# Token rows of a mixture-of-experts stage moved by indirect DMA, and the embedding products placed in the routing stage

## The chip, the cores and the metric

One core of a Trainium2 chip runs the whole program in one launch. The metric is device time in microseconds (us) from start to end of that launch. A core has TensorE (PE in the profile; its weight loads are PEld), VectorE (DVE), ScalarE (ACT), GpSimd (POOL) and SyncE (SP), each with an instruction stream of its own, and 16 DMA engines. The streams meet only at semaphores.

## What is computed

A trunk of two layers on 512 tokens of width 1024, all in fp32. Layer 0 ends in a dense SwiGLU; layer 1 in eight experts, of which each token uses two. Then each layer adds a gated product of a per-layer input embedding p.

```python
def moe_swiglu(h, w_router, w_gate, w_up, w_down):
    logits = (h @ w_router).astype(jnp.float32)
    top_val, top_idx = lax.top_k(logits, TOP_K)          # 2 of 8
    top_w = jax.nn.softmax(top_val, axis=-1)
    combine = jnp.sum(jax.nn.one_hot(top_idx, N_EXPERTS) * top_w[..., None], axis=-2)
    y = jnp.zeros_like(h)
    for e in range(N_EXPERTS):
        y = y + combine[..., e:e + 1] * swiglu(h, w_gate[e], w_up[e], w_down[e])
    return y
...
        x = x + moe_swiglu(rmsnorm(x, ffn_norm[i]), w_router[j], w_exp_gate[j], w_exp_up[j], w_exp_down[j])
        g = jax.nn.sigmoid(rmsnorm(x, ple_norm[i]) @ w_ple_gate[i])
        x = x + g * (p[i] @ w_ple_proj[i])
```

The widths are 1024 (D), 1408 (F_EXP, 11 blocks of 128) per expert, and 256 for p.

## The kernel before

x and h stand transposed in SBUF: 128 partitions, 8 feature blocks (KC), 512 tokens (T) as columns. Everywhere but in the experts a matrix product is made of three fp32r matmuls of 128x512 per block (`product`, L745 to L747): high and low parts of the weights (`w_hi`, `w_lo`, which ACT and POOL make from `w_raw`) by high and low parts of h. In the experts the weights stay fp32; each source matmul is two records in the trace.

**Routing.** `first_units((6,), EXPERTS)` makes the logits. They are turned, DVE's `routing` finds the two largest per token, ACT makes the softmax share with an Exp, and 14 matmuls (L1223, L1226; 28 records) count how many tokens of each expert come before each token: its rank, the slot that it has in that expert's list of CAP = 160. `turn_h` meanwhile transposes h_hi and h_lo so that tokens are partitions (32 and 32 transposes); ACT and DVE copy them back over h_hi and h_lo. `tops` holds by how much the fullest expert exceeds each multiple of 160; every engine loads it and runs a round of all experts if it is positive. Here one round runs, of four that are tested.

**One expert.** DVE's `select` compares ranks with the numbers 0 to 159, which gives a 0/1 matrix `sel` (512 tokens x 160 slots). PE's `gather` multiplies h by it (64 matmuls of 128x160, L1151) into banks 6 and 7, from where ACT and DVE copy to `hg`. Then 11 times `gate_and_up` (two units of 8 source matmuls, 16 records each, L1100) and 8 times `down` (11 source matmuls, 22 records). `turn_selection` transposes `sel` and broadcasts the combine weights (`slot_w`), by which DVE scales the down outputs. `turn_outputs` transposes the outputs in two halves, and `scatter(m)` (three fp32r matmuls of 128x512, L1181) spreads them over the tokens, one feature block at a time, to be added to x by DVE (L2142). Scatters and the second half of the turned outputs of expert e stand between the gate and up units of expert e + 1, and the gather for e + 1 stands between up and down of e. After the last expert its eight scatters follow alone.

**Weights of experts** come through a ring of six slots (`ring_a`, `ring_b`), one DMA of 512 KB (gate, up) or 704 KB (down) per unit, which SP issues as soon as PE is done with the unit that held the slot.

**After the experts** every engine leaves its rounds (`moe_done`), ACT squares x block by block, DVE adds, `norm_total` sums over partitions, ACT takes the root, and DVE makes the next h. Between, PE makes the embedding products `pp` of layer 1 (48 matmuls of 128x512). `first_units((2, 3))` then starts the gated embedding product, whose first two weight units SP loads after the experts.

```python
def gathered_expert(first=False, last=False):            # PE
    for f in range(FB):
        gate_and_up(f)
        if f == 0 and not first:
            turn_outputs(1)
        if 1 <= f <= KC and not first:
            scatter(f - 1)
        if f == FB - 2:
            turn_selection()
    if not last:
        gather()
    for m in range(KC - 2):
        down(m)
```

## Time and profile before

| what | us |
|---|---|
| median of 3 runs (lowest, highest) | 2401.89 (2400.51, 2402.85) |
| the profiled execution's own time | 2403.88 |
| span of its trace | 2402.0 |
| PE busy, share of the span | 2230.6 (93%) |
| weight loads of PE | 1844.1 (77%) |
| DVE busy | 865.3 (36%) |
| ACT busy | 728.3 (30%) |
| POOL busy | 516.7 (22%) |
| mean DMA rate | 108 GB/s |

The mean granted clock of PE is 0.964 of full speed. Busy shares are means over stages that differ: the experts of layer 1 take from about 1593 to 2289 us of the span, and there PE and DMA are both much busier than the mean, and ACT and POOL hardly at all. The profiled execution is 2 us above the median of the runs, its span 0.1 us above.

### The profile page before, as it was taken

How to read it: one execution, taken by the hardware profiler on the slowest of the kernel's cores; microseconds unless marked ns; L12 is line 12 of the kernel's file. 1: busy time of each engine (PE TensorE's matmuls, PEld its weight loads, DVE VectorE, ACT ScalarE, POOL GpSimd, SP SyncE). 2: the span in 40 equal slices, each digit the busy share in tenths (PEclk: the TensorE clock that was granted, in tenths of full speed). 3: DMA queues.
4: the chain of work that ended last, by engine and by line, in shares of the span. 5: the costliest groups of instructions: out<-in, count | busy, mean ns of one | idle time of the engine just before them, and what ended most of it. 6: DMA issues, size and time to landing. Idle time of an engine off the chain costs nothing.

```text
span 2402.0 us, 31454 instructions
## 1 busy us (share of the span) xinstructions
PE 2230.6 (93%) x11558; PEld 1844.1 (77%) x11559; DVE 865.3 (36%) x1696; ACT 728.3 (30%) x1170; POOL 516.7 (22%) x217
## 2 busy tenths in 40 slices
PE   5999899997999998699999999789999999999967
PEld 3766467876888886576655787579999999999955
DVE  7554532264221245635453225511212112121154
ACT  4433433335532323433443333300100000000044
POOL 2312123442444442232211344200000000000011
PEclk8999999998999999899999999879999999999988
DMA  4311113332332331221111233147766676766702
GB/s 102 80 53 42 35 53 88 97 96 61 96 105 87 96 109 58 64 79 53 44 42 44 71 96 88 45 139 204 212 188 192 197 200 192 199 192 197 214 22 67
DMA packets 507758, 258.24 MB, mean 108 GB/s; under 512 B 21526, under 2 KB 504342, under 8 KB 507682
## 3 DMA queue, kind: packets, MB, share of 16 engines
q1 hardware_dynamic: 507618, 257.20, 38.2%
q8 instruction: 48, 0.79, 0.1%
q14 instruction: 28, 0.23, 0.0%
q0 software_dynamic: 64, 0.02, 0.0%
HBM read 255.07 MB, written 2.10 MB: 107 GB/s over the span
## 4 chain that ended last, share of the span: by engine, by line
PE 51%; issue 38%; DVE 6%; ACT 3%; POOL 1%; DMA 0%; DVEq 0%; ACTq 0%; POOLq 0%; SPq 0%
PE ps L745 14%; PE ps L747 14%; PE ps L746 14%; PE ps L820 3%; PE ps L795 3%; PE ps L807 2%; POOL w_lo L677 1%; DVE rstd L1762 1%; ACT w_hi L1324 1%; DVE tmp L2209 1%; DMA x_tok<-in_x_dram 0%; DVE tmp L1775 0%; PE ps L884 0%; PE ps L784 0%; DVE q_m L1792 0%
## 5 line engine op out<-in xcount | busy, mean ns | idle before, releaser
L677 POOL TENSOR_TENSOR w_lo<-w_raw,w_hi 128x1024 fp32r<-128x1024 f32 (+3 forms) x211 | 515.2, 2442 | 1854.0 <-ACT w_hi L1324 1854.0
L745 PE MATMUL ps<-h_hi,w_hi 128*128 128x512 f32 x1240 | 516.9, 417 | 61.4 <-DVE h_lo L1772 26.0
L746 PE MATMUL ps<-h_lo,w_hi 128*128 128x512 f32 x1240 | 492.3, 397 | 0.0
L747 PE MATMUL ps<-h_hi,w_lo 128*128 128x512 f32 x1240 | 492.1, 397 | 0.0
L1324 ACT ACTIVATE w_hi<-w_raw 128x1024 fp32r<-128x1024 f32 (+1 forms) x211 | 242.3, 1150 | 566.1 <-PE ps L747 566.0
L745 PEld LDWEIGHTS ps<-h_hi,w_hi 128*128 128x128 f32 x1240 | 240.2, 194 | 129.8 <-issue 64.7
L1100 PE MATMUL ps<-hg,ring_a 128*128 128x160 f32 x2048 | 290.7, 301 | 0.9 <-DVE hg L2137 0.9
L1100 PEld LDWEIGHTS ps<-hg,ring_a 128*128 128x128 f32 x2048 | 285.6, 191 | 4.3 <-issue 1.1
L747 PEld LDWEIGHTS ps<-h_hi,w_lo 128*128 128x128 f32 x1240 | 238.1, 192 | 52.2
L746 PEld LDWEIGHTS ps<-h_lo,w_hi 128*128 128x128 f32 x1240 | 239.2, 193 | 49.5 <-issue 5.7
L1606 ACT ACTIVATE silu<-ps 128x160 f32<-128x160 f32 x88 | 26.7, 303 | 393.8 <-PE ps L1100 393.8
L2114 DVE TENSOR_TENSOR ga<-silu,ps 128x160 f32<-128x160 f32 x88 | 28.3, 321 | 325.2 <-PE ps L1100 325.2
L1100 PE MATMUL ps<-hg,ring_b 128*128 128x160 f32 x768 | 108.2, 299 | 0.0
L1100 PEld LDWEIGHTS ps<-hg,ring_b 128*128 128x128 f32 x768 | 106.7, 190 | 1.9
L1100 PE MATMUL ps<-ga,ring_b 128*128 128x160 f32 x704 | 98.6, 300 | 0.5 <-DVE ga L2114 0.5
L1100 PE MATMUL ps<-ga,ring_a 128*128 128x160 f32 x704 | 96.9, 299 | 0.0
L1100 PEld LDWEIGHTS ps<-ga,ring_b 128*128 128x128 f32 x704 | 96.1, 190 | 0.7 <-DVE ga L2114 0.7
L1758 DVE TENSOR_TENSOR rstd<-rstd,sq 128x512 f32<-128x512 f32 x56 | 81.4, 1454 | 40.9 <-ACT sq L1330 39.3
L1100 PEld LDWEIGHTS ps<-ga,ring_a 128*128 128x128 f32 x704 | 96.1, 190 | 0.0
L1828 DVE COPY pt<-ps 128x384 f32<-128x384 f32 x64 | 27.0, 422 | 169.9 <-PE ps L807 169.9
L807 PEld LDWEIGHTS ps<-const,probs 128*128 128x128 f32 x320 | 39.8, 142 | 58.7 <-issue 51.5
L2056 DVE TENSOR_TENSOR tmp<-sg,ps 128x512 f32<-128x512 f32 x30 | 18.8, 683 | 167.4 <-PE ps L747 167.4
(262 smaller groups left out, 2914.3 us busy)
## 6 DMA issues: line engine op xcount, KB each, us to landing
w_raw<-in_w_in_dram SPq DMA_DIRECT2D x92, 512.0 KB, 3.7
ring_a<-in_w_exp_gate_dram SPq DMA_DIRECT2D x64, 512.0 KB, 3.9
ring_a<-in_w_exp_up_dram SPq DMA_DIRECT2D x64, 512.0 KB, 4.3
ring_b<-in_w_exp_down_dram SPq DMA_DIRECT2D x32, 704.0 KB, 5.9
ring_a<-in_w_exp_down_dram SPq DMA_DIRECT2D x32, 704.0 KB, 5.5
ring_b<-in_w_exp_gate_dram SPq DMA_DIRECT2D x24, 512.0 KB, 4.1
ring_b<-in_w_exp_up_dram SPq DMA_DIRECT2D x24, 512.0 KB, 4.4
w_raw<-in_w_ffn_gate_dram SPq DMA_DIRECT2D x22, 512.0 KB, 3.8
```

Source lines behind the costliest of these rows:

```text
L677: nc.gpsimd.tensor_tensor(w_lo[:, s, 0:n * width], w_raw[:, s, 0:n * width], w_hi[:, s, 0:n * width].bitcast(F32), ALU.subtract).then_inc( ...
L745: nc.tensor.matmul(dst, wh, hi[:, k, :], start=(first and i == 0), stop=False)
L746: nc.tensor.matmul(dst, wh, lo[:, k, :], start=False, stop=False)
L747: matmul = nc.tensor.matmul(dst, wl, hi[:, k, :], start=False, stop=(last and i == n - 1))
L795: last = nc.tensor.matmul(ps[:, bank, c:c + n], q(h)[:, qb * P:(qb + 1) * P], k(h)[:, 0:n], start=True, stop=True)
L807: last = nc.tensor.transpose(ps[:, 4 + kb % 2, (qb - kb) * P:(qb - kb + 1) * P], probs[:, h % 2, at_col:at_col + P], ident)
L820: last = nc.tensor.matmul(ps[h % 2 * HD:(h % 2 + 1) * HD, 6, kb * P:T], v(h, kb), pt[:, o:o + n], start=(kb == 0), stop=(kb == TB - 1), sk ...
L1100: last = nc.tensor.matmul(ps[:, bank, 0:CAP], ring[slot][:, k * P:(k + 1) * P], acts[:, k, :], start=(k == 0), stop=(k == chunks - 1))
L1324: A(w_hi[:, s, 0:n], w_raw[:, s, 0:n], ACT.Copy).then_inc(hi_done, t.hi_done.inc())
L1758: V.tensor_tensor(rstd[:], rstd[:], sq[:, s, :], ALU.add).then_inc(sum_ready, t.sum_ready.inc())
L1828: V.tensor_copy(pt[:, o:o + n], ps[:, 5, 0:n]).then_inc(pt_odd, t.pt_odd.inc())
L2114: V.tensor_tensor(ga[:, f, :], silu[:, f % 2, :], ps[:, (2 * f + 1) % UNIT_BANKS, 0:CAP], ALU.mult)\
```

## The change

Rows of h and of the experts' outputs go through two tensors in HBM, `h_rows` (512 x 1024) and `y_rows` (8 x 160 rows of 1024).

- Routing: norm leaves an unsplit `h_full`; `turn_h` transposes that (32 transposes), ACT copies all of it to `h_tok`, SP stores it in eight DMAs. The embedding products of layer 1 (`embed`) stand behind, and ACT copies them to `pp` and splits two `w_ple_gate` units ahead, before its Exp.
- Per round: DVE makes `sel` of all eight experts at once; PE's `pick_tokens` multiplies it by the token numbers, split in two digits (8 small matmuls per expert); DVE's `take_idx` makes integer lists `idx`. `destinations` finds for every token its two rows in `y_rows` and its two shares.
- Per expert: POOL issues two indirect DMAs (128 and 32 rows of 4 KB) for the next expert's h rows, PE's `turn_rows` transposes them (16 transposes), and POOL stores the turned outputs with two DMAs. `select`, `turn_selection`, `gather`, `scatter`, `slot_w` and the adds to x are gone from the experts.
- At the end: POOL waits for the stores, issues eight indirect DMAs of 128 rows of 4 KB; ACT scales, DVE combines, PE transposes, DVE adds to x; ACT squares 128 tokens at a time and DVE reduces. The embedding products no longer stand there.

PE's stream from the logits to the first gather, before (const is the identity or ones; `route` holds the masks of which tokens use which expert):

```order
3019 L1213 MATMUL ps<-const,tmp 128x8 x4
3020 L1083 MATMUL ps<-const,h_hi 128x128 x32
3021 L1089 MATMUL ps<-const,h_lo 128x128 x32
3022 L1223 MATMUL ps<-route,const 128x8 x10
3023 L1226 MATMUL ps<-route,const 128x8 x4
3024 L259 UNCONDITIONAL_BRANCH
3025 L259 ISA
3026 L1236 TENSOR_LOAD tops
```

and after, from the turned logits on (48 matmuls of `p_hi` and `p_lo` stand where the dots are):

```order
3019 L1161 MATMUL ps<-const,h_full 128x128 x16
3020 L1276 MATMUL ps<-const,tmp 128x8 x4
3021 L1161 MATMUL ps<-const,h_full 128x128 x16
...
3069 L822 MATMUL ps<-p_hi,w_lo 128x512
3070 L1288 MATMUL ps<-route,const 128x8 x10
3071 L1291 MATMUL ps<-route,const 128x8 x4
...
3077 L1229 MATMUL ps<-token,sel 128x2 x4
3078 L1232 MATMUL ps<-token,sel 32x2 x4
```

The embedding products now stand ahead of the rank count, and token picks where the gather of 160 columns stood.

PE's stream at the turn from up to down of the first expert, before (the last two rows of the gather) and then after:

```order
3095 L1151 MATMUL ps<-sel,h_hi 128x160 x4
3096 L1151 MATMUL ps<-sel,h_lo 128x160 x4
3097 L1120 REGISTER_ALU
3098 L1100 MATMUL ps<-ga,ring_b 128x160 x22
3099 L1098 REGISTER_ALU
3100 L1100 MATMUL ps<-ga,ring_a 128x160 x22
```

```order
3145 L1182 MATMUL ps<-hg,ring_a 128x160 x16
3146 L1239 REGISTER_ALU
3147 L1245 MATMUL ps<-const,rows_in 128x128
3148 L1246 MATMUL ps<-const,rest_in 128x32
...
3163 L1202 REGISTER_ALU
3164 L1182 MATMUL ps<-ga,ring_b 128x160 x22
3165 L1180 REGISTER_ALU
```

Eight pairs of short transposes stand where 64 matmuls of 160 columns stood.

POOL's stream at the end of the round after the change (before, POOL had nothing there):

```order
111 L766 DMA y_rows<-rows_out 128x1024
112 L767 DMA y_rows<-rest_out 32x1024
113 L766 DMA y_rows<-rows_out 128x1024
114 L767 DMA y_rows<-rest_out 32x1024
115 L782 DMA first_tok<-y_rows,dest 128x1024
116 L782 DMA second_tok<-y_rows,dest 128x1024
```

The last expert's stores and the eight indirect reads that follow them are new between the last down product and the next norm.

```diff
+        for n in range(2):
+            load(cols(a["w_ple_gate"][l], KC, n * P), KC, P)
+        for half in range(2):
+            for b in range(TB):
+                sp.wait_ge(htok_ready, t.htok_ready.next())
+                sp.dma_start(h_rows[b * P:(b + 1) * P, half * T:(half + 1) * T], h_tok[:, b, half * T:(half + 1) * T])\
+                    .then_inc(h_stored, 16)
...
+    ahead = l % 2
+    with turns(sp, KC // 2 - ahead, {loads: 2}) as m:
         for s in range(2):
-            load(cols(a["w_ple_gate"][l], KC, m * 2 * P + s * P), KC, P)
+            load(cols(a["w_ple_gate"][l], KC, (m + ahead) * 2 * P + s * P), KC, P)
...
+        split_lo(KC, P), split_lo(KC, P)
+        pool.wait_ge(h_stored, 16 * 2 * TB)
+        pool.wait_ge(tops_ready, t.tops_ready.next())
...
+                def gather_rows(e):
+                    for rows_to, picked in ((rows_in, idx), (rest_in, idx_rest)):
+                        pool.indirect_dma_start(rows_to[:], None, h_rows[:, :], bass.IndirectOffsetOnAxis(ap=picked[:, e:e + 1], axis=0))\
+                            .then_inc(rows_landed, 16)
+                def store_rows(e):
+                    pool.wait_ge(yhi_ready, t.yhi_ready.next(2))
+                    pool.wait_ge(ylo_ready, t.ylo_ready.next(2))
+                    pool.dma_start(y_rows[e * CAP:e * CAP + P, :], rows_out[:]).then_inc(y_stored, 16)
+                    pool.dma_start(y_rows[e * CAP + P:(e + 1) * CAP, :], rest_out[:]).then_inc(y_stored, 16)
+                    t.y_stored.add(32)
+                pool.wait_ge(idx_ready, t.idx_ready.next())
+                gather_rows(0)
+                pool.wait_ge(idx_ready, t.idx_ready.next())
+                for e in range(EXPERTS):
+                    pool.wait_ge(gathered, t.gathered.next(KC // 2))
+                    if e + 1 < EXPERTS:
+                        gather_rows(e + 1)
+                    store_rows(e)
+                pool.wait_ge(dest_ready, t.dest_ready.next())
+                pool.wait_ge(y_stored, t.y_stored.now())
+                for b in range(TB):
+                    for n, rows_to in enumerate((first_tok, second_tok)):
+                        pool.indirect_dma_start(rows_to[:, b, :], None, y_rows[:, :], bass.IndirectOffsetOnAxis(ap=dest[:, n, b:b + 1], axis=0))\
+                            .then_inc((tok_landed0, tok_landed1, tok_landed2, tok_landed3)[b], 16)
...
+    def turn_h(half, banks):
+        for b in range(TB):
+            if half and b == TB - 1:
+                pe.wait_ge(htok_ready, t.htok_ready.now() + 1)
             for k in range(KC // 2):
-                last = nc.tensor.transpose(ps[:, bank, k * P:(k + 1) * P],
...
+                last = nc.tensor.transpose(ps[:, banks[b], k * P:(k + 1) * P],
+                                           h_full[:, half * (KC // 2) + k, b * P:(b + 1) * P], ident)
+            last.then_inc(hf_turned, t.hf_turned.inc())
+    def embed(half):
+        s = next_unit()
+        for n in range(4):
+            block = half * 4 + n
+            bank = PP_BANKS[l % 2][block]
+            if bank in PP_BANKS[l % 2][:block]:
+                pe.wait_ge(pp_ready, t.pp_ready.now() + PP_BANKS[l % 2].index(bank) + 1)
+            last = product(ps[:, bank, :], s, [(c * 4 * P + n * P, c) for c in range(2)], p_hi, p_lo)
+        last.then_inc(unit_done, t.unit_done.inc())
...
+    def pick_tokens():
+        for e in range(EXPERTS):
+            pe.wait_ge(sel_ready, t.sel_ready.next())
+            bank = 5 if e else 4
+            for b in range(TB):
+                nc.tensor.matmul(ps[:, bank, 2 * e:2 * e + 2], sel[:, e % 2, b, 0:P], token[:, b, :],
+                                 start=(b == 0), stop=(b == TB - 1))
+            for b in range(TB):
+                last = nc.tensor.matmul(ps[0:REST, bank, 32 + 2 * e:34 + 2 * e], sel[:, e % 2, b, P:CAP], token[:, b, :],
+                                        start=(b == 0), stop=(b == TB - 1))
+            last.then_inc(idx_done, t.idx_done.inc())
...
+    def turn_rows():
+        pe.wait_ge(rows_landed, t.rows_landed.next(32))
+        pe.wait_ge(idx_ready, t.idx_ready.now())
+        pe.wait_ge(yhi_ready, t.yhi_ready.now())
+        pe.wait_ge(ylo_ready, t.ylo_ready.now())
         for pair in range(KC // 2):
+            for k in (2 * pair, 2 * pair + 1):
+                nc.tensor.transpose(ps[:, 4 + pair, k % 2 * CAP:k % 2 * CAP + P], rows_in[:, k * P:(k + 1) * P], ident)
+                last = nc.tensor.transpose(ps[:, 4 + pair, k % 2 * CAP + P:(k % 2 + 1) * CAP], rest_in[:, k * P:(k + 1) * P],
+                                           ident[0:REST, 0:REST])
+            last.then_inc(gathered, t.gathered.inc())
...
             gate_and_up(f)
             if f == 0 and not first:
                 turn_outputs(1)
-            if 1 <= f <= KC and not first:
...
         if not last:
-            gather()
+            turn_rows()
...
+        turn_h(0, (0, 1, 2, 3))
...
+        turn_h(1, (4, 7, 6, 0))
+        pe.wait_ge(htok_ready, t.htok_ready.next(2 * TB))
+        embed(0), embed(1)
         pe.wait_ge(logits_taken, t.logits_taken.next())
-        turn_h()
...
+        pe.wait_ge(pp_ready, t.pp_ready.next(KC))
...
+                pick_tokens()
+                turn_rows()
                 gathered_expert(first=True)
                 with turns(pe, EXPERTS - 2, per_expert):
                     gathered_expert()
                 gathered_expert(last=True)
                 turn_outputs(1)
-                for m in range(KC):
-                    scatter(m)
+                for b in range(TB):
+                    pe.wait_ge(z_ready, t.z_ready.next())
+                    for half in range(2):
+                        for k in range(KC // 2):
+                            last = nc.tensor.transpose(ps[:, 2 * b + half, k * P:(k + 1) * P],
+                                                       first_tok[:, b, (half * (KC // 2) + k) * P:(half * (KC // 2) + k + 1) * P], ident)
+                        last.then_inc(z_turned, t.z_turned.inc())
...
-    pe.wait_ge(plo_ready, t.plo_ready.now())
...
+        embed(0), embed(1)
...
+        norm_total(0)
...
+    def take_h(half, banks):
+        for b in range(TB):
+            act.wait_ge(hf_turned, t.hf_turned.next())
+            A(h_tok[:, b, half * T:(half + 1) * T], ps[:, banks[b], :], ACT.Copy).then_inc(htok_ready, t.htok_ready.inc())
...
+        take_h(0, (0, 1, 2, 3))
+        act.wait_ge(logits_taken, t.logits_taken.next())
+        take_h(1, (4, 7, 6, 0))
+        for half in range(2):
+            split_hi()
+            act.wait_ge(unit_done, t.unit_done.next())
+            for n in range(half * 4, half * 4 + 4):
+                embedded(n, PP_BANKS[1][n])
...
+                for b in range(TB):
+                    landed_b = (t.tok_landed0, t.tok_landed1, t.tok_landed2, t.tok_landed3)[b]
+                    act.wait_ge(landed_b.sem, landed_b.next(32))
+                    A(first_tok[:, b, :], first_tok[:, b, :], ACT.Copy, scale=share[:, 0, b:b + 1]).then_inc(z_scaled, t.z_scaled.inc())
+                for b in range(TB):
+                    act.wait_ge(tokens_added, t.tokens_added.next())
+                    act.wait_ge(sum_part, t.sum_part.now())
+                    A(sq[:].rearrange("p s t -> p (s t)").rearrange("p (k n) -> p k n", k=KC), x[:, :, b * P:(b + 1) * P], ACT.Square)\
+                        .then_inc(sq_part, t.sq_part.inc())
+                    t.sum_part.add()
...
+    V.tensor_tensor(route[:, 3], route[:, 4], route[:, 7], ALU.add).then_inc(mask_ready, t.mask_ready.inc())
...
-    dve.wait_ge(htok_turned, t.htok_turned.next(4 * TB))
...
+def destinations():
...
+        V.reduce_sum(dest_f[:, n, :], route[:, n], mybir.AxisListType.X)
...
+        V.tensor_tensor(share[:, n, :].unsqueeze(2), within[:, n, :].unsqueeze(2), route[:, 10, :, n:n + 1], ALU.mult)
+    V.tensor_copy(dest[:], dest_f[:]).then_inc(dest_ready, t.dest_ready.inc())
...
-        V.tensor_copy(comb_e[:], comb_tab[:, :, bass.ds(e, 1)])
...
         for b in range(TB):
-            last = V.tensor_scalar(sel[:, b, 0:CAP], const[:, K_SLOTS:K_SLOTS + CAP], rank_e[:, b, :], None, ALU.is_equal)
...
+            last = V.tensor_scalar(sel[:, e % 2, b, :], const[:, K_SLOTS:K_SLOTS + CAP], rank_tab[:, b, e:e + 1], None, ALU.is_equal)
+        last.then_inc(sel_ready, t.sel_ready.inc())
+    def take_idx(e0, e1):
+        dve.wait_ge(idx_done, t.idx_done.next(e1 - e0))
...
+            last = V.scalar_tensor_tensor(out=out_to[:, e0:e1].unsqueeze(2), in0=part[:, :, 0:1], scalar=32.0,
+                                          in1=idx_low[0:n, 0:e1 - e0, :], op0=ALU.mult, op1=ALU.add)
...
+        last.then_inc(idx_ready, t.idx_ready.inc())
...
+        V.tensor_copy(y_t[:, m, :], ps[:, (2 * FB + m) % UNIT_BANKS, 0:CAP]).then_inc(y_taken, t.y_taken.inc())
...
+    def add_tokens(b):
+        for half in range(2):
+            dve.wait_ge(z_turned, t.z_turned.next())
+            part = x[:, half * (KC // 2):(half + 1) * (KC // 2), b * P:(b + 1) * P]
+            last = V.tensor_tensor(part, part, ps[:, 2 * b + half, :].rearrange("p (k n) -> p k n", k=KC // 2), ALU.add)
+        last.then_inc(tokens_added, t.tokens_added.inc())
...
+                select(0), select(1)
+                take_idx(0, 1)
+                for e in range(2, EXPERTS):
+                    dve.wait_ge(idx_done, t.idx_done.now() + e - 2)
+                    select(e)
+                take_idx(1, EXPERTS)
+                destinations()
+                take_rows()
...
+                t.y_stored.add(32)
+                for b in range(TB):
+                    landed_b = (t.tok_landed0, t.tok_landed1, t.tok_landed2, t.tok_landed3)[b]
+                    dve.wait_ge(landed_b.sem, landed_b.next(32))
+                    dve.wait_ge(z_scaled, t.z_scaled.next())
+                    V.scalar_tensor_tensor(out=first_tok[:, b, :], in0=second_tok[:, b, :], scalar=share[:, 1, b:b + 1],
+                                           in1=first_tok[:, b, :], op0=ALU.mult, op1=ALU.add).then_inc(z_ready, t.z_ready.inc())
+                    if b:
+                        add_tokens(b - 1)
+                add_tokens(TB - 1)
+                for b in range(TB):
+                    dve.wait_ge(sq_part, t.sq_part.next())
+                    V.reduce_sum(rstd[:, b * P:(b + 1) * P], sq[:].rearrange("p s t -> p (s t)").rearrange("p (k n) -> p n k", k=KC),
+                                 mybir.AxisListType.X).then_inc(sum_part, t.sum_part.inc())
+                dve.wait_ge(sum_part, t.sum_part.now())
```

## Rows read from the trace of the kernel before

**Rows 1.** Windows of core 0: us, busy per engine (x records), PEclk, DMA share, GB/s
```profile
600.00:800.00 200.00, 200.00 (x884) 165.68 (x883) 44.58 (x34) 80.58 (x76) 86.65 (x35) 1.00 0.33 97
1600.00:1800.00 200.00, 200.00 (x1479) 198.27 (x1478) 35.26 (x101) 16.67 (x44) 0.00 (x0) 1.00 0.73 205
```
**Rows 2.** Timeline of PE, first expert's end: start, us, operation, count
```profile
1639.28 0.60 PE L1161 MATMUL ps<-const,sel 128*128 128x128 f32 x4
...
1640.15 1.25 PE L1168 MATMUL ps<-sel,comb_e 128*128 128x160 f32 x8
1641.24 4.51 PE L1100 MATMUL ps<-hg,ring_a 128*128 128x160 f32 x32
1645.48 0.68 PE L1151 MATMUL ps<-sel,h_hi 128*128 128x160 f32 x4
...
1652.70 6.18 PE L1100 MATMUL ps<-ga,ring_b 128*128 128x160 f32 x44
```
**Rows 3.** Timeline of PE, gate and up units of the second expert
```profile
1682.74 4.51 PE L1100 MATMUL ps<-hg,ring_a 128*128 128x160 f32 x32
1686.98 0.50 PE L1181 MATMUL ps<-sel_t,y_hi 128*128 128x512 f32 x1
...
1687.78 4.51 PE L1100 MATMUL ps<-hg,ring_b 128*128 128x160 f32 x32
```
**Rows 4.** Timeline of PE, routing stage; in brackets idle before, and its releaser
```profile
1568.82 4.43 PE L1223 MATMUL ps<-route,const 128*128 128x8 f32 x20 [7.82 <-DVE h_lo L1961]
...
1578.43 1.14 PE L1151 MATMUL ps<-sel,h_hi 128*128 128x160 f32 x4 [3.47 <-DVE sel L2109]
...
1593.24 11.43 PE L1100 MATMUL ps<-hg,ring_a 128*128 128x160 f32 x64 [0.86 <-DVE hg L2137]
```
**Rows 5.** Timeline of DVE, routing stage
```profile
1561.84 0.17 DVE L1943 TENSOR_SCALAR route<-route 128x4 f32<-128x4 f32 x1 [6.33 <-ACT route L1649]
...
1575.50 0.32 DVE L1973 TENSOR_SCALAR tops<-gate 1x1 int32<-1x1 f32 x4
```
**Rows 6.** Timeline of PE, from the last down units to the gated product
```profile
2282.36 6.14 PE L1100 MATMUL ps<-ga,ring_b 128*128 128x160 f32 x44
...
2303.77 0.77 PE L745 MATMUL ps<-p_hi,w_hi 128*128 128x512 f32 x1 [5.97 <-issue]
...
2324.13 0.47 PE L745 MATMUL ps<-h_hi,w_hi 128*128 128x512 f32 x1 [3.85 <-POOL w_lo L677]
```
**Rows 7.** Timeline of DVE, end of the rounds and start of the next norm
```profile
2302.43 0.06 DVE L2197 MEMSET gate<- 128x1 f32 x1 [3.57 <-issue]
...
2316.61 1.42 DVE L1775 SCALAR_TENSOR_TENSOR tmp<-x,gains,rstd 128x512 f32<-128x512 f32 x2
```
**Rows 8.** Groups by line, 1500 to 2402 us: busy, mean ns, idle before
```profile
L2142 DVE TENSOR_TENSOR x<-x,ps 128x512 f32<-128x512 f32 x64 | 43.9, 687 | 17.5 <-PE ps L1181 17.4
L2106 DVE TENSOR_SCALAR sel<-const,rank_e 128x160 fp32r<-128x160 f32 x32 | 7.5, 299 | 0.3
L1324 ACT ACTIVATE w_hi<-w_raw 128x1024 fp32r<-128x1024 f32 x14 | 14.8, 1056 | 26.5 <-PE ps L747 26.4
```
**Rows 9.** DMA issues, whole span: KB each, median us to landing
```profile
ring_a<-in_w_exp_gate_dram SPq DMA_DIRECT2D x64, 512.0 KB, 3.9
...
x_tok<-in_x_dram SPq DMA_DIRECT2D x1, 2048.0 KB, 11.5
...
k_all<-scan POOLq DMA_DIRECT2D x2, 12.0 KB, 4.1
```
**Rows 10.** Windows again: DMA rates at the start, in the experts, PE clock after them
```profile
8.00:10.00 2.00, 0.00 (x0) 0.00 (x0) 1.85 (x5) 0.00 (x0) 0.00 (x0) 1.00 1.03 422
...
1610.00:1615.00 5.00, 5.00 (x39) 5.00 (x38) 0.32 (x1) 0.30 (x1) 0.00 (x0) 1.00 0.88 251
...
1639.00:1645.00 6.00, 6.00 (x48) 6.00 (x47) 1.97 (x9) 1.38 (x3) 0.00 (x0) 1.00 1.17 322
...
2304.00:2308.00 4.00, 4.00 (x10) 0.50 0.00 0
```

438 lines of the change are left out of this document (203 added, 235 removed).

## The prediction

> **What bounds the kernel now.** I read the windows first. From 1600 to 1800 us PE is busy for all of the 200 us at full clock, while DVE has 35, ACT 17 and POOL 0 [rows 1]; this holds for the whole stretch of the experts, which begins with the first gate unit at 1593.24 [rows 4] and ends with the last down unit at 2282.36 + 6.14 = 2288.50 [rows 6]. That is 695.3 us, 29% of the span, and in it the time is the sum of what PE issues. Next comes the timeline of PE, for what one step of an expert costs from its start to the start of the next (the printed durations overlap, so I use starts). Last come the timelines of the two ends of that stretch, routing and the way to the next norm: there PE waits for others (7.82 and 3.47 in [rows 4], 5.97 and 3.85 in [rows 6]), and the chain that runs over DVE, ACT and DMA counts, not PE's work.
>
> **Inside the experts.** Four steps of PE change.
> - Gather: 1645.48 to 1652.70, 7.22 us [rows 2]. Seven of the eight stand between up and down units: 7 x 7.22 = 50.5 us go.
> - Turned selection and broadcast weights: 1639.28 to 1641.24, 1.96 us [rows 2]; 8 x 1.96 = 15.7 go.
> - Scatter: 1686.98 to 1687.78, 0.80 us [rows 3]; 56 of the 64 stand in the experts: 44.8 go.
> - `turn_rows` comes in. Eight transposes take 1639.28 to 1640.15, 0.109 each [rows 2]; 16 of them 1.74, seven times 12.2.
>
> The sum is -50.5 - 15.7 - 44.8 + 12.2 = -98.8 us; the stretch becomes 596.5, 74.6 per expert. The y transposes, the 528 records of products and the copies of DVE and ACT stay in kind. DVE's new copy of y has the size of the multiplication that it replaces. A down product needs the last `ga`, for which the gather was cover; `turn_rows` with 1.74 us still covers a silu and a multiplication of some 0.3 us each.
>
> This holds only if rows and weights arrive. The rows: POOL issues the reads for expert e + 1 behind the stores of e - 1, which wait for the second half of the turned outputs, early in expert e; they are needed when its 22 gate and up units end, 22 x 2.12 = 47 us after its start, some 41 us after the issue. Against that stand 1.31 MB (160 rows of 4 KB in and out), which at 322 GB/s [rows 10] is 4.1 us, plus the 4.1 of a small DMA from POOL [rows 9]. The cover is five times what it must be. The weights: a unit takes 2.12 us (32 records, two units, from 1682.74 to 1686.98 [rows 3]), and its 512 KB every 2.12 us is 247 GB/s; in the first expert, which has no scatters, DMA did 251 with PE busy throughout, and 322 in a burst [rows 10]. With the rows the mean is (17.3 + 1.3) MB / 74.6 us = 250 GB/s. A slot's load is issued five units ahead, 10.6 us, and lands after 3.9 [rows 9], which leaves 6.7 us. I take no stall, and bound it by the whole 4.1 us of row traffic once per expert: 0 to 8 x 4.1 = 33 us.
>
> **Routing.** Before, PE was done with 64 transposes 7.82 us ahead of 1568.82, when the rank count began; it waited for DVE's copies [rows 4]. Those copies go, and 32 of the transposes (3.5 us at 0.109). Added are 48 embedding matmuls: 0.226 us each at full clock (200 us / 884) [rows 1], 0.40 at the half clock that they met before (10 in 4 us at 0.50) [rows 10], so 10.8 to 19.2; I take 13, most of it at full clock, since PE no longer has the lull ahead of them. The first half of the transposes now fills PE's wait for the turned logits, about 2 us. The count then starts at 1561 - 3.5 - 2 + 13 = 1568.5, where it was. A second path must be looked at: ACT's Exp now stands behind eight copies of h, two weight splits of 1.06 [rows 8] and eight copies of pp, and DVE waits for it (it waited 6.33 before, until 1561.84 [rows 5]). After the last embedding product ACT still has one split, four copies and the Exp with its table, about 5 us, as long as the rank count of 28 records (3 us at full, 6.2 at half clock). So the two tie. SP's eight stores of h end well before. I put `tops` at 0, bounds -2 and +8.
>
> From `tops` to the first gate unit it was 1593.24 - 1575.50 = 17.7 us [rows 4, 5], most of it the first gather at half clock. Now: load and branch 0.9, `select(0)` 1.2 (four of 0.299 [rows 8]), eight picks of 0.22 (the rate of the rank count, 28 in 6.2) 1.8, `take_idx` 0.9, then seven more experts paced by PE's picks, 7 x 1.8 less what overlaps, 11; `take_idx` 1; then DVE's 17 short operations of `destinations`, 3.2, beside PE's `turn_rows` 3.5, and the hg copies, 1. That is 21, so +3; with picks at full clock -4, which is the other bound. The first rows have 11 us to land in, under DVE's selects. Sum of routing: **+3**, bounds -6 and +12.
>
> **After the experts.** Here a DMA round trip takes the place of eight scatters. Before, 2288.50 to the first gated product at 2324.13 is 35.6 us [rows 6]. Now, from the last down unit:
> - outputs turned and copied: 2.4;
> - two stores, 0.66 MB: two issues, 4.1 for a DMA of POOL [rows 9] and the bytes: to 8;
> - eight indirect reads, 4.19 MB with rows of 4 KB: x_tok came in such rows and DMA ran at 422 GB/s then [rows 9, 10], so 10 us and the latency of 4.1: the last pair is there at 22;
> - its scaling 1.06, combination 1.4, transposes 1.3, adds 2 x 0.687 [rows 8]: to 27;
> - the four squares share one buffer, so three of ACT's (1.06) and four of DVE's reductions (1.1 to 1.4, two widths of 512) alternate: 8.5, to 36;
> - leaving the rounds, 3.57 [rows 7]: to 40;
> - sum over partitions, root, reciprocal, first h: 8.7 (with 5 of it as before the 2316.61 of [rows 7]): to 49.
>
> The first product starts 13 us later after the last down unit than before, and its 48 products then run at the pace of h, which before was ahead of them, 1 us more: **+14**. The embedding products that leave this stage were no cost there: they ran under the squares and the root; what goes is the 3.85 for POOL's w_lo. If the reads come at x_tok's whole rate, 2.1 MB in 11.5 us [rows 9], they take 23 and the stage +27; if two of the steps overlap better, +5.
>
> By the Trainium skill (DMA: Bandwidth & Descriptors, section on the anatomy of one DMA on the gpsimd path) a DMA of this kind costs a fixed 2.0 us plus bytes at 436 GB/s. An estimate from that page makes the two DMA terms 5 us shorter and the result 2315; no row here has a large DMA from POOL.
>
> **Sum.** -98.8 + 3 + 14 = -81.8. Against the profiled execution, 2403.9, that gives 2322; it was 2 above the median, to which I refer the forecast: 2401.9 - 81.8 = 2320 us.
>
> **Rivals.**
> - A, as summed, 2303 to 2335: chance 0.60.
> - B, the weight ring runs dry. Rows of 4 KB share the 16 DMA engines with weight packets of 512 B, and the burst of 704 KB loads already runs at 322 GB/s [rows 10]. At 4.1 us in seven experts: 2320 + 29 = 2349. For it: the margin is 6.7 us; against: PE did not wait once at 251 and 322. Chance 0.15.
> - C, the end is cheaper, because each of the two latencies of 4.1 is half of that and the squares overlap with the adds, 17 us less in all: 2303. Chance 0.10.
> - D, DVE's selects keep POOL from writing the first gather's descriptors. `select` takes 0.299 for 160 columns [rows 8], which is fast for its size. If the gather goes out only behind the last select, its rows land 6 us after that, and routing grows by 5: 2325. Chance 0.09. The Trainium skill (SBUF — State Buffer, "Who interferes with whom") has this rule: a tensor_scalar in its two-port mode locks GpSimd out of the port that writes descriptors.
> - E, slower than before: POOL makes indirect descriptors so slowly that rows come late for every expert. Up to 41 us from issue they are free; each us beyond counts seven times. At 41 + 82 / 7 = 53 us the gain is gone, at 58 the time is 2320 + 7 x 17 = 2439. For it: 12 KB took 4.1 us from POOL [rows 9]; against: that is latency, not rate. Chance 0.05.
> - B and the slow end of the tail and routing cannot meet 82 us; some unseen stall that just balances: 0.01.
>
> **Numbers.** Faster by over 0.2% (what a measurement of this kernel can tell from no change, 5 us): 0.60 + 0.15 + 0.10 + 0.09 = 0.94; the same 0.01; slower 0.05. The range takes A and D whole, half of C and nearly all of B's cases up to its full price: 2303 to 2348, holding some 0.8.
>
> **What would show it.** PE's windows in the experts should stay full at clock 1.00, with experts 74.6 us apart; a gap ahead of a product on the ring, released by DMA, is B. A wait of `turn_rows` for its rows in the first expert only is D, in every expert E. The first gate unit should come near 1596, the last down unit near 2193, and the first gated product 49 us behind that. If the clock stays at half through the embedding products, routing is at its upper bound. The forecast fails most easily in the tail, which rests on DMAs of a kind that the trace hardly has.

## The result, and the profile after

| | before | after |
|---|---|---|
| median, us | 2401.97 (2400.51 to 2402.85) | 2348.28 (2347.13 to 2350.84, 4 runs) |
| ratio | | 0.978, 95% interval 0.976 to 0.980 |
| profiled execution: span, its own time, us | 2402.0, 2403.9 | 2345.3, 2347.13 |

Forecast were 2320 us and 2303 to 2348. The kernel is 53.7 us faster, not 81.8, and the time lies 0.3 us above the range. The spans differ by 56.7 us, by landmarks in both timelines:

| stretch | before | after | difference | forecast |
|---|---|---|---|---|
| start to the reciprocal ahead of the routing | 1531.69 | 1539.09 | +7.4 | 0 |
| reciprocal to the first gate unit | 61.55 | 57.84 | -3.7 | +3 |
| first gate unit to the end of the last down unit | 695.3 | 618.9 | -76.4 | -98.8 |
| last down unit to the first gated product | 35.6 | 52.2 | +16.6 | +13 |
| the rest | 77.9 | 77.3 | -0.6 | +1 |

The reciprocal is DVE's, in the norm ahead of the routing. Its line before, then the four landmarks after; those of before that are missing here stand in [rows 4] and [rows 6]:
```profile
1531.69 3.35 DVE L1762 RECIPROCAL rstd<-rstd 128x512 f32<-128x512 f32 x1 [3.02 <-ACT rstd L1335]
```
```profile
1539.09 3.35 DVE L1859 RECIPROCAL rstd<-rstd 128x512 f32<-128x512 f32 x1 [3.02 <-ACT rstd L1402]
...
1596.93 3.30 PE L1182 MATMUL ps<-hg,ring_a 128*128 128x160 f32 x11 [0.86 <-DVE hg L2253]
...
2209.68 6.14 PE L1182 MATMUL ps<-ga,ring_b 128*128 128x160 f32 x44
...
2267.99 0.77 PE L820 MATMUL ps<-h_hi,w_hi 128*128 128x512 f32 x1 [7.84 <-DVE h_lo L1869]
```

Windows of the kernel after, columns as in [rows 1]; the second and third are two experts in a row, the last two lie at the start of the later one:
```profile
1600.00:1800.00 200.00, 200.00 (x1448) 197.01 (x1448) 20.02 (x56) 13.85 (x40) 6.03 (x8) 0.99 0.88 238
...
1646.48:1723.46 76.98, 76.98 (x562) 75.52 (x561) 8.38 (x23) 5.41 (x15) 3.01 (x4) 1.00 0.91 243
1723.46:1802.03 78.57, 78.57 (x563) 77.04 (x561) 8.42 (x23) 5.41 (x15) 3.02 (x4) 0.98 0.88 237
...
1725.00:1727.00 2.00, 2.00 (x11) 1.24 (x10) 0.49 (x1) 0.44 (x1) 0.00 (x0) 0.90 1.21 289
1727.00:1729.00 2.00, 2.00 (x8) 2.00 (x8) 0.49 (x1) 0.00 (x0) 0.00 (x0) 0.50 1.21 294
```
PE is still busy throughout and never waits for weights, with DMA at 0.88 to 0.91 instead of 0.73. But an expert takes 76.98 or 78.57 us, not 74.6, and the longer one has 2 to 4 us at half clock behind its transposes. Of the seven sets of transposes that stand in the experts, three have such a stretch behind them. The timeline of PE at those transposes, against [rows 2]:
```profile
1646.48 0.27 PE L1245 MATMUL ps<-const,rows_in 128*128 128x128 f32 x1
1646.68 0.24 PE L1246 MATMUL ps<-const,rest_in 32*128 32x32 f32 x1
1646.86 0.33 PE L1245 MATMUL ps<-const,rows_in 128*128 128x128 f32 x1
1647.11 0.24 PE L1246 MATMUL ps<-const,rest_in 32*128 32x32 f32 x1
...
1649.88 6.25 PE L1182 MATMUL ps<-ga,ring_b 128*128 128x160 f32 x44
```
From 1646.48 to 1649.88 the sixteen take 3.40 us; a pair takes 0.43 where two of the 0.109 of [rows 2] would take 0.22. A change of columns alone shows no such cost: `turn_outputs` goes from operands of 128*128 to 128*32, and four of each take 0.44 and 0.43 us from start to start (L1216 at 1825.05, L1219 at 1825.49, the next product at 1825.92).

The routing, which answers to [rows 4] and [rows 5]; the last embedding product begins at 1571.49:
```profile
1571.49 0.39 PE L822 MATMUL ps<-p_hi,w_lo 128*128 128x512 f32 x1
1571.72 2.29 PE L1288 MATMUL ps<-route,const 128*128 128x8 f32 x20
...
1579.88 1.02 PE L1229 MATMUL ps<-token,sel 128*128 128x2 f32 x4 [4.97 <-DVE sel L2214]
...
1590.85 0.45 PE L1245 MATMUL ps<-const,rows_in 128*128 128x128 f32 x1 [1.27 <-DMA rest_in<-h_rows,idx_rest]
```
The rank count ended at 1574.9, but DVE waited until 1576.54, for ACT, which after the last embedding product had one split, four copies of pp, a table load of 1.28 us and the Exp to do; `tops` follows:
```profile
1576.54 0.17 DVE L2044 TENSOR_SCALAR route<-route 128x4 f32<-128x4 f32 x1 [14.21 <-ACT route L1725]
...
1577.66 0.32 DVE L2060 TENSOR_SCALAR tops<-gate 1x1 int32<-1x1 f32 x4
```
POOL's first gather, under DVE's selects:
```profile
1582.14 1.54 POOL L760 DMA_INDIRECT rows_in<-h_rows,idx  x1 [6.67 <-DVE idx_rest L2225]
```
The end, on DVE, which answers to [rows 7]:
```profile
2240.57 2.58 DVE L2260 TENSOR_TENSOR x<-x,ps 128x512 f32<-128x512 f32 x4
2243.07 1.86 DVE L2316 TENSOR_REDUCE rstd<-sq 128x128 f32<-128x1024 f32 x1
2246.12 1.87 DVE L2316 TENSOR_REDUCE rstd<-sq 128x128 f32<-128x1024 f32 x1 [1.18 <-ACT sq L1746]
...
2257.96 0.06 DVE L2324 MEMSET gate<- 128x1 f32 x1 [3.52 <-issue]
```
The reductions take 1.86 us where I had 1.1 to 1.4, and the eight indirect reads keep POOL 1.24 us apart:
```profile
2223.07 0.99 POOL L782 DMA_INDIRECT first_tok<-y_rows,dest  x1 [3.21 <-DMA y_rows<-rest_out]
2224.37 0.96 POOL L782 DMA_INDIRECT second_tok<-y_rows,dest  x1 [0.30 <-issue]
```
The DMA engines are full meanwhile (the last two columns of a window are DMA share and GB/s):
```profile
2227.00:2229.00 2.00, 0.00 (x0) 0.00 (x0) 0.00 (x0) 0.00 (x0) 1.69 (x2) 0.50 0.95 322
...
2235.00:2237.00 2.00, 1.41 (x7) 1.42 (x8) 1.86 (x4) 1.15 (x1) 0.00 (x0) 0.50 1.01 410
```
Last, the 7.4 us that no step had, in the groups by line: before, then after.
```profile
L746 PE MATMUL ps<-a_lo,w_hi 128*128 128x512 f32 x176 | 68.5, 389 | 0.0
```
```profile
L821 PE MATMUL ps<-a_lo,w_hi 128*128 128x512 f32 x176 | 69.6, 395 | 0.0
```
All products whose moving tile lies in slab0 (with a_, o_ and m_: 3 x 432 = 1296) became 6 or 7 ns longer, most of them 395 instead of 389, and 1296 x 6 ns = 7.8 us; those with h_ stayed (397 and 398). The diff touches none of them, but it lays h_hi and h_lo, 32768 bytes as before, into a slab of their own with 32 bytes of slack, so slab0 to slab3 and all tiles behind them begin 32 bytes off their old places.

### The profile page after: what moved, and what is told of

The parts are those of the page before. It is cut to its first block, busy times and chain, and to the rows that moved or that the text cites. A ratio compares the mean times of both kernels' runs of the same rounds, so it can differ in the third digit from the quotient of the medians.

```text
span 2345.3 us, 29848 instructions
## 1 busy us (share of the span) xinstructions
PE 2155.7 (92%) x10918; PEld 1757.3 (75%) x10919; DVE 801.0 (34%) x1536; ACT 715.0 (30%) x1137; POOL 549.6 (23%) x257
## 4 chain that ended last, share of the span: by engine, by line
PE 81%; DVE 7%; issue 5%; ACT 4%; POOL 1%; DMA 1%; DVEq 0%; ACTq 0%; POOLq 0%; SPq 0%
PE ps L1182 25%; PE ps L820 15%; PE ps L822 15%; PE ps L821 15%; PE ps L896 3%; PE ps L871 3%; PE ps L883 2%; DVE rstd L1859 1%; POOL w_lo L719 1%; PE ps L1245 1%; DVE tmp L2333 1%; ACT w_hi L1391 1%; DVE tmp L1875 1%; PE ps L1246 1%; DMA x_tok<-in_x_dram 0%
## 5 line engine op out<-in xcount | busy, mean ns | idle before, releaser
L766 POOL DMA_DIRECT2D y_rows<-rows_out x8 | 4.8, 599 | 597.1 <-DVE rest_out L2247 597.1
L1182 PE MATMUL ps<-ga,ring_b 128*128 128x160 f32 x704 | 103.3, 309 | 0.5 <-DVE ga L2235 0.5
L1855 DVE TENSOR_TENSOR rstd<-rstd,sq 128x512 f32<-128x512 f32 x48 | 76.0, 1583 | 39.2 <-ACT sq L1397 38.8
```

The source lines that it names most:

```text
L1182: last = nc.tensor.matmul(ps[:, bank, 0:CAP], ring[slot][:, k * P:(k + 1) * P], acts[:, k, :], start=(k == 0), stop=(k == chunks - 1))
L1855: V.tensor_tensor(rstd[:], rstd[:], sq[:, s, :], ALU.add).then_inc(sum_ready, t.sum_ready.inc())
```

## The experiments

Times are medians of four runs (five for the kernel with all parts); the kernel before had 2397.6 to 2400.7 us beside them, 2402.0 beside the first result. They ran on three chips. The changed kernel was run again on one of them, beside double_rows, grouped_tail and best: 2352.61 us. It is the chip of slabs_back, rows_grouped, rest_full and embed_back too, and for these four 2352.61 is the nearer comparison than 2348.28. A line of dots in a fence stands for lines left out, and an edit is shown by its main lines.

### slabs_back: the addresses
```
-        def slab(name, nbytes):
+        def slab(name, nbytes, slack=8):
...
-            sb(name, [P, nbytes // 4 + 8])
+            sb(name, [P, nbytes // 4 + slack])
...
-        at_h = slab("slab_h", 32768)
+        at_h = slab("slab_h", 32768, 0)
```


> The changed kernel with one edit: the new slab for h_hi and h_lo is made without its 32 bytes of slack, so that slab0 to slab3 begin at the addresses that they had before the change (slab0 at a multiple of 1024 bytes and not 32 bytes behind one). Nothing else moves. Theory S, that a moving operand 32 bytes off slows the 128x512 products: those with o_hi, o_lo, m_hi, m_lo, a_hi, a_lo took 389 ns in the kernel before and 395 in the changed one, a pace of 0.2265 and 0.2333 us, and 3 x (176 + 128 + 128) = 1296 of them stand in the two layers; they go back to 389 ns, the first gate product of the experts comes about 7.5 us earlier, and the time falls from 2348 to about 2340.5 us. Rival W, that the 7.4 us ahead of the routing are wander of the clock near the start of this one execution, and the 395 ns an accident of the profile: the products stay at 395 ns and the time at 2348 us, within 1.5.

2344.09 us (2341.41 to 2347.48). Groups by line:
```profile
L821 PE MATMUL ps<-a_lo,w_hi 128*128 128x512 f32 x176 | 68.5, 389 | 0.0
```
Timeline of DVE:
```profile
1527.10 3.35 DVE L1859 RECIPROCAL rstd<-rstd 128x512 f32<-128x512 f32 x1 [2.30 <-ACT rstd L1402]
```
The products are back at 389 ns, and the reciprocal comes at 1527.10, 12 us earlier. The edit moves the tiles behind slab3 back as well, which slabs_64 below holds apart. Against 2348.28 the median is 4 us lower (the span 5.8), against the changed kernel on the same chip 8.5. What the first comparison lacks of 12: the experts took 3.0 us more, as four of seven have the low clock and the first is 1.0 slower, and what is behind them 3.1 more, which I did not take apart.

### before_shifted: the other direction
```
+        sb("shift", [P, 8])
         at0, at1, at2, at3 = slab("slab0", 65536), slab("slab1", 16384), slab("slab2", 17408), slab("slab3", 8192)
```


> The kernel before with one edit: a spare tile of 32 bytes ahead of slab0, so that slab0 to slab3 begin 32 bytes later and nothing else changes. It is the other direction of putting the slabs back, where the third reciprocal of layer 1 came at 1527.10 us instead of 1539.09 and the products with a_hi, a_lo, m_lo and o_lo took 389 ns instead of 395. Theory S (the start address of the moving operand): the products of slab0 go from 389 to 395 ns, the start of the experts comes 7 to 12 us later, and the time rises from 2401 to about 2409 us. Rival W (the changed kernel's other edits ahead of the routing, or wander): the products stay at 389 ns, the time within 2 us of 2401.

2409.61 us (2408.51 to 2411.09) against 2398.16, ratio 1.0046 (1.0029 to 1.0063); the products take 395 ns and the reciprocal comes at 1538.99:
```profile
1538.99 3.35 DVE L1763 RECIPROCAL rstd<-rstd 128x512 f32<-128x512 f32 x1 [3.02 <-ACT rstd L1336]
```
Theory S holds: 32 spare bytes cost 7 us up to the reciprocal and 7 to 15 in all by the interval.

### slabs_64: 32 bytes, or a large boundary
```
-        at_h = slab("slab_h", 32768)
-        at0, at1, at2, at3 = slab("slab0", 65536), slab("slab1", 16384), slab("slab2", 17408), slab("slab3", 8192)
+        at_h = slab("slab_h", 32768, 16)
+        at0, at1, at2, at3 = slab("slab0", 65536), slab("slab1", 16384), slab("slab2", 17408), slab("slab3", 8192, 0)
```


> The changed kernel with slab0 to slab3 64 bytes behind their addresses in the kernel before, where the changed kernel has them 32 bytes behind (slab_h has 64 bytes of slack, slab3 none); the tiles allocated behind slab3 (const, tmp, sq, rstd) stay at the changed kernel's addresses. Theory S64, that what slows the products is an operand that begins on an odd multiple of 32 bytes: the products with a_hi, a_lo, m_lo, o_lo take 389 ns, the third reciprocal of layer 1 comes between 1524 and 1533 us as in every kernel with slab0 on its old address (1531.7, 1527.1, 1532.6), and not between 1536 and 1542 as in every one 32 bytes off; the time is near 2344 us. Theory S1024, that slab0 has to begin on a large boundary (its old address is a multiple of 1024): 395 ns and 2348 to 2352 us. Theory C, that the tiles behind slab3 matter: also 395 ns or a late reciprocal, with 389 ns ruled out.

2346.42 us (2344.66 to 2351.03), reciprocal at 1533.66; a_lo and o_lo at 388 and 389 ns, m_lo at 391, a_hi at 392 to 394, o_hi and m_hi by w_lo at 393. Between 600 and 800 us, at full clock, PE made 881 matmuls, against 884 at the old addresses and 876 at 32 bytes off. In all ten profiles with slab0 32 bytes off the reciprocal comes between 1536.7 and 1541.2, in the five at the old addresses between 1524.1 and 1532.6; the means are 10.1 us apart. This one is nearer to the latter. S64 holds for somewhat more than half of the effect (5 of the 8 matmuls), and the tiles behind slab3, which stayed 32 bytes off here, are not needed for that part. What makes the rest, and the time, which five experts with a low clock hide, stays open.

### rows_grouped and rest_full: what a row transpose costs
```
+                    for k in range(KC):
+                        nc.tensor.transpose(ps[:, 4 + k // 2, k % 2 * CAP:k % 2 * CAP + P], rows_in[:, k * P:(k + 1) * P], ident)
                     for pair in range(KC // 2):
                         for k in (2 * pair, 2 * pair + 1):
-                            nc.tensor.transpose(ps[:, 4 + pair, k % 2 * CAP:k % 2 * CAP + P], rows_in[:, k * P:(k + 1) * P], ident)
...
```


> The changed kernel with the 16 row transposes of an expert in another order: first the eight of 128x128 from rows_in, then the eight of 32x32 from rest_in, where the changed kernel takes one of each in turn. The sixteen took 3.40 us there, 0.25 and 0.18 us a piece, against the 0.109 us a piece that I took from transposes of 128x128 alone. Theory A, that each change between a 128-row and a 32-row operand costs about 0.1 us: fifteen changes become one, the sixteen take 1.7 to 2.1 us, and with eight experts the time falls by 8 x 1.4 = 11 us, to about 2337; the low clock behind the transposes (three of seven experts in the profile) may go as well, 4 us more. Rival O, that a 32x32 transpose and the one ahead of it are dear by themselves: the stretch stays within 0.3 us of 3.40 and the time within 2.5 us of 2348.

2330.00 us (2327.31 to 2332.03). Timeline of PE:
```profile
1642.89 1.04 PE L1244 MATMUL ps<-const,rows_in 128*128 128x128 f32 x8
1643.86 0.68 PE L1247 MATMUL ps<-const,rest_in 32*128 32x32 f32 x8
1644.47 6.24 PE L1182 MATMUL ps<-ga,ring_b 128*128 128x160 f32 x44
...
1718.04 1.04 PE L1244 MATMUL ps<-const,rows_in 128*128 128x128 f32 x8
```
The sixteen take 1.58 us instead of 3.40: fifteen changes between operands of 128 and of 32 rows became one, 1.82 / 14 = 0.13 us each. Every expert takes 75.15 us, and the windows of the experts show clock 1.00. Theory A foresaw 1.7 to 2.1 us and 2337; more came of it.

In rest_full the order stays and the operand changes; rest_in gets 128 rows, which one more memset of DVE in the routing makes zero:
```
...
-                            last = nc.tensor.transpose(ps[:, 4 + pair, k % 2 * CAP + P:(k % 2 + 1) * CAP], rest_in[:, k * P:(k + 1) * P],
-                                                       ident[0:REST, 0:REST])
+                            last = nc.tensor.matmul(ps[:, 4 + pair, k % 2 * CAP + P:(k % 2 + 1) * CAP], rest_in[:, k * P:(k + 1) * P],
+                                                    ident[:, 0:REST], start=True, stop=True)
...
+                V.memset(rest_in[:], 0.0).then_inc(dve_step, t.dve_step.inc())
```


> The changed kernel with the operand of the small transposes made whole: rest_in has 128 partitions, rows 32 to 127 zeroed once in the routing while VectorE waits, and its transpose is a product of 128 partitions by 32 columns of the identity. The order stays one large, one small. Theory A (the dear thing is the change between a 128-row and a 32-row operand): with no such change left, the sixteen take 1.1 to 1.8 us instead of 3.40, and the time falls by 8 x 1.6 to 2.3 = 13 to 18 us, to 2330 to 2335. Rival O (small products are dear in themselves, whatever the operand's height): within 2.5 us of 2348. This and the grouped order should agree if A holds; if only this one gains, it is the height of the operand and not the change between heights.

2335.52 us (2330.87 to 2339.29). The sixteen take 2.26 us (a product is two records where a transpose is one), an expert 75.82, all at clock 1.00:
```profile
1648.54 0.27 PE L1245 MATMUL ps<-const,rows_in 128*128 128x128 f32 x1
1648.65 0.31 PE L1246 MATMUL ps<-const,rest_in 128*128 128x32 f32 x2
1648.80 0.31 PE L1245 MATMUL ps<-const,rows_in 128*128 128x128 f32 x1
```
Both ways out of the change of height gain, so theory A holds. The Trainium skill (TensorEngine Tiling (Array Packing), "Key Properties") says that a change of tiling mode drains TensorE. The 0.13 us of a change of rows here agrees; the change of columns alone at `turn_outputs` showed no cost. The low clock went with the change of height in both.

### before_no_scatter: the price of a removed step
```
-                    for tile, part in ((0, y_hi), (0, y_lo), (1, y_rest)):
-                        last = nc.tensor.matmul(ps[:, 4 + m % 2, :], part[:, m * P:(m + 1) * P], sel_t[:, tile, :],
-                                                start=(part is y_hi), stop=(part is y_rest))
-                    last.then_inc(scattered, t.scattered.inc())
+                    pe.nop().then_inc(scattered, t.scattered.inc())
```


> The kernel before without the three products of every scatter (the token rows are not summed back into x, and the output is not the reference's); the signals and VectorE's adds stay. It measures the price of a removed scatter, which I took as 0.80 us from start to start. Theory P, the prediction's price: an expert's period falls from 88.22 to 88.22 - 8 x 0.80 = 81.8 us, and the time by 7 x 6.4 = 45 us, to about 2356. Theory M, that a removed block gives back only its own pace of 3 x 0.232 = 0.695 us, since the product behind it starts as late as before: a period of 82.7 us and 39 us less, about 2362.

2355.69 us (2355.01 to 2367.24). The same product in two experts, kernel before and this one:
```profile
1640.15 1.25 PE L1168 MATMUL ps<-sel,comb_e 128*128 128x160 f32 x8
...
1728.31 1.25 PE L1168 MATMUL ps<-sel,comb_e 128*128 128x160 f32 x8
```
```profile
1632.58 1.25 PE L1168 MATMUL ps<-sel,comb_e 128*128 128x160 f32 x8
...
1715.16 1.25 PE L1168 MATMUL ps<-sel,comb_e 128*128 128x160 f32 x8
```
88.16 against 82.58 us: a scatter gives back 5.58 / 8 = 0.70, not 0.80. Theory M holds by the period, and by the stretch of the experts, 656.2 us against 695.3, the 39 that it foresaw. The median alone would have pointed to P: it fell by 42.5, to P's 2356. But this run's reciprocal is also the earliest of all, 1524.1, and the last eight scatters went too, neither of which is a price of a scatter in an expert.

### embed_back: the second half of the change undone
```
                     pe.wait_ge(htok_ready, t.htok_ready.next(2 * TB))
-                    embed(0), embed(1)
...
                     norm_total(0)
+                pe.wait_ge(plo_ready, t.plo_ready.now())
+                embed(0), embed(1)
```


> The changed kernel with the second part of the change undone: the eight embedding products of layer 1 stand behind the last norm's total again, as in the kernel before, and p_hi and p_lo of layer 1 lie in a part of slab0 that the experts leave alone; the gate weights of the last stage are no longer fetched ahead. My prediction costed the move into the routing at nothing there (the routing decisions of VectorE were to be later anyway). The trace after shows the rank products at 1571.72, straight behind the last embedding product, with the mask ready at about 1562. Theory R, that the embedding products now set the routing: undone, the rank products start at about 1562.5, tops comes 9 to 11 us earlier, and at the end the first gated product comes about 5 us later behind the reciprocal (10.9 us before, 5.75 after): the time falls by 4 to 6 us, to 2342 to 2344. Rival N, the prediction's own reading, that the routing waits for VectorE and ScalarE in any case: nothing gained in the routing, 5 us lost at the end, 2353.

2354.16 us (2348.74 to 2356.80), 6 slower than 2348.28 and 1.6 slower than on the same chip. Each theory missed half:
```profile
1562.18 3.90 PE L1285 MATMUL ps<-route,const 128*128 128x8 f32 x20 [2.86 <-DVE route L2029]
```
```profile
2274.23 0.77 PE L818 MATMUL ps<-h_hi,w_hi 128*128 128x512 f32 x1 [4.64 <-ACT pp L1696]
```
The rank count starts 9.5 us earlier and the routing takes 49.3 us instead of 57.8, as theory R says. At the end the first gated product comes 14.4 us behind the reciprocal instead of 5.75, since ACT's splits and copies of pp stand between its blocks of h: 8.7 lost, all that the routing gained. The 6 us are in the experts, 625.1 us against 618.9: six of seven have the low clock, where it was three. So placing the embedding in the routing was worth about nothing in the changed kernel.

### grouped_embed_wait: the embedding where PE waits
```
-                    embed(0), embed(1)
...
                             turn_outputs(1)
+                            pe.wait_ge(plo_ready, t.plo_ready.now())
+                            embed(0)
+                            pe.wait_ge(yhi_ready, t.yhi_ready.now())
+                            pe.wait_ge(ylo_ready, t.ylo_ready.now())
+                            embed(1)
                             for b in range(TB):
```


> The changed kernel with grouped row transposes (2330.0 us) and the eight embedding products of layer 1 neither in the routing nor behind the norm, but in TensorE's 14.6 us wait between the last outputs' transposes and the first token rows; p_hi and p_lo lie where the experts leave them alone, ScalarE copies four banks ahead of the first scaling and four between the scalings, and the gate weights are no longer fetched ahead. In this form it holds where one round of the experts is taken, as here. Theory R (the 11.3 us of embedding products set the routing, and are free in that wait): from the reciprocal to the first gate product 47 us instead of 55.3, the end unchanged, the time 2330 - 8.5 = 2321.5. Rival D (ScalarE's split and copies push the scalings of the token rows back, and the products on a busier TensorE change nothing else): the end 2 to 4 us longer, 2324 to 2326.

2320.51 us (2319.86 to 2321.58), 9.5 below the grouped kernel. The routing takes 47.5 us (to 1588.17), and the end 53.2, 0.6 longer than in the grouped one:
```profile
2190.58 0.60 PE L1217 MATMUL ps<-const,y_t 128*32 128x128 f32 x4
2205.93 1.93 PE L1318 MATMUL ps<-const,first_tok 128*128 128x128 f32 x8 [3.55 <-DVE first_tok L2315]
```
PE's wait there falls from 14.8 us in the grouped kernel (14.6 in the changed one) to 3.55, and the 11.3 us of products are nearly free. Theory R holds.

### double_rows: how near the ring was to running dry
```
+                                for rows_to, picked in ((spare_in, idx), (spare_rest, idx_rest)):
+                                    pool.indirect_dma_start(rows_to[:], None, h_rows[:, :], bass.IndirectOffsetOnAxis(ap=picked[:, e:e + 1], axis=0))\
+                                        .then_inc(spare_landed, 16)
```


> The changed kernel with grouped row transposes (2330.0 us) and every fetch of an expert's token rows issued twice by POOL, the second into tiles that nobody reads: 0.655 MB and two indirect transfers more for each expert, and nothing else moves. It asks how near rivals B and E of the prediction are (a weight ring that runs dry, descriptors that come late), now that an expert's period is 75.15 us and the DMA share of the expert windows 0.90 to 1.00 against 0.70 before. Theory F (TensorE sets the pace and the ring has slack): period 75.15, time within 2 us of 2330. Theory B (the transfers are at their limit): 0.655 MB at 250 GB/s is 2.6 us an expert, seven times, so 2348.

2331.12 us (2328.37 to 2336.72). Waits of PE in the experts:
```profile
PE ps L1190 <- DMA ring_a<-in_w_exp_up_dram: 1.7, 3, 0.8
```
A fourth wait, 0.2 us, is for `ring_b`. Of six periods two keep about 75.15 us (75.15 and 75.23), four take 75.6 to 76.2, with a DMA share of 0.97 to 1.00 and 253 to 257 GB/s instead of 248. The experts together take 605.8 us instead of 602.6. Theory F holds by the median, but the ring's slack ends here: 3.5% more bytes bring the first waits for weights.

### grouped_sums_on_pe and grouped_tail: the squares
```
-                                V.reduce_sum(rstd[:, b * P:(b + 1) * P], sq[:].rearrange("p s t -> p (s t)").rearrange("p (k n) -> p n k", k=KC),
-                                             mybir.AxisListType.X).then_inc(sum_part, t.sum_part.inc())
+                    for k in range(KC):
+                        last = nc.tensor.matmul(ps[:, 0, b * P:(b + 1) * P], ones, squares[b % 3][:, k, :], start=(k == 0), stop=(k == KC - 1))
```


> The changed kernel with grouped row transposes (2330.0 us) and the last norm's sums of squares made by TensorE: ScalarE squares the four token blocks into three buffers (sq and the two halves of tmp), TensorE sums over partitions and chunks at once (8 products of 128x128x128 a block into bank 0), and VectorE's four reductions of 1.86 us and the norm's total of 2.08 us go. In the changed kernel the last tokens are added at about 2243.1, the four squares and reductions take turns until 2254.1, and the root follows at 2261.5. Theory T (that chain sets the end): the last square ends 1.1 us behind the last addition, eight products at half clock take about 2 us more, the root comes 9 to 12 us earlier, 2318 to 2321 us in all. Rival Q (the leaving of the rounds, 3.5 us, and the table load were the wait, and only the reductions beyond them count): 4 us, 2326.

2328.73 us (2324.65 to 2329.45): a gain of 1.3 us, less than both theories had. PE:
```profile
2224.76 3.78 PE L1244 MATMUL ps<-sq,const 128*128 128x128 f32 x16 [3.97 <-ACT sq L1762]
2228.33 1.91 PE L1325 MATMUL ps<-const,first_tok 128*128 128x128 f32 x8
...
2241.96 0.59 PE L1342 MATMUL ps<-const 128*128 128x8 f32 x2 [4.88 <-issue]
```
The sums stand ahead of the transposes that DVE's adds wait for, and PE spends 4.88 us between its last sum and the product behind the rounds, where the profile names no releaser. In grouped_tail the reductions stay on DVE and only the buffers are three:
```
+                    A(squares[b % 3], x[:, :, b * P:(b + 1) * P], ACT.Square).then_inc(sq_part, t.sq_part.inc())
...
-                                act.wait_ge(sum_part, t.sum_part.now())
-                                A(sq[:].rearrange("p s t -> p (s t)").rearrange("p (k n) -> p k n", k=KC), x[:, :, b * P:(b + 1) * P], ACT.Square)\
```


> The changed kernel with grouped row transposes (2330.0 us) and the last norm's squares in three buffers (sq and the two halves of tmp) instead of one: ScalarE squares block b when its tokens are added, the first one between two scalings, and VectorE reduces block b-2 between the additions. The reductions (1.86 us each) and the squares (1.06 us) no longer take turns: VectorE's own work from the first combination on is 4 x (1.28 + 1.28 + 1.86) = 17.7 us and one square, where the changed kernel took 24. Theory T: the root comes 5 to 6 us earlier, 2324 to 2325 us. Rival Q, from the run with the sums on TensorE, which gained 1.3 us alone (TensorE made the products ahead of the transposes that VectorE waited for, and needed 4.9 us to leave its rounds): TensorE's leaving or the late additions bound the end again, and no more than 2 us come of it.

2328.24 us (2326.45 to 2331.03). From the last down unit to the first gated product it is 48.3 us instead of 52.6, so the 4 us are in the trace, but this profile's reciprocal ahead of the routing is 4 us later than the grouped one's, and the medians lie within each other's spread. By the time alone it is unsettled.

### after_again, best and best_plain


> The changed kernel once more, without an edit, on the same chip and beside the runs of this call, so that their differences are not differences between chips: 2348 us, between 2343 and 2352, since the low clock behind the row transposes comes in some experts and not in others (1.6 us each), and differs from run to run.

2352.61 us (2347.98 to 2353.27), ratio 0.979 (0.978 to 0.981): four experts of seven with a low clock.

best has slabs_back, the grouped transposes, the embedding in the wait, three buffers, and one line more:
```
+                    A(warm[:], const[:, K_IDENT:K_IDENT + 1], ACT.Sqrt)
                     act.wait_ge(moe_done, t.moe_done.next())
```


> All that the runs pointed to in one kernel: slabs at their old addresses, the row transposes grouped, the embedding products of layer 1 in TensorE's wait at the end, the last squares in three buffers, and one square root of a spare element ahead of the last norm, so that ScalarE's table load of 1.28 us is over before the total is there. By the single runs: 2320.5 (grouped, embedding in the wait), less 7 to 12 for the addresses, less 5 for the squares, less 1.3 for the table: 2302 to 2307 us. If the parts share a wait (the squares behind ScalarE's copies of the embedding banks), up to 2311.

2312.21 us (2309.55 to 2315.96, 5 runs), ratio 0.963 (0.962 to 0.965), 40 below after_again on the same chip, but 5 above the 2302 to 2307 that were expected, and 1 above the 2311 for parts that share a wait.

> The kernel with all the parts (2312.2 us) without its two edits to the last norm: slabs at their old addresses, the row transposes grouped, the embedding products of layer 1 in TensorE's wait at the end; one buffer of squares, no square root ahead of time. In the kernel with all the parts TensorE began the norm's total at 2225.70 though VectorE had signalled at 2223.06. Theory T (the three buffers and the table gain 5 to 6 us there as well, only less than alone because the adds come late): 2317 us. Rival Q (TensorE's leaving of its rounds bounds the end, and the edits bring nothing beside the embedding): 2312 us, within 1.5.

2315.33 us (2310.93 to 2315.91). From the reciprocal ahead of the routing to the next one, 696.0 us in best and 697.0 in best_plain: the two edits to the norm give 1 us there. The medians, from two chips, differ by 3.1, between what T (5) and Q (none) foresaw, so neither is settled. In best PE starts the total at 2225.70, with DVE's signal at 2223.06 and no work since 2213.37, and the profile says only "issue":
```profile
2225.70 2.06 PE L849 MATMUL ps<-rstd,const 128*128 128x512 f32 x2 [12.33 <-issue]
```
What holds it there was not tried.

## Why the prediction missed

By the spans the miss is 81.8 - 56.7 = 25.1 us, and the steps make it up: 22.4 in the experts, 7.4 ahead of the routing, -6.7 in the routing, 2.0 at the end.

- **Experts, -98.8 forecast, -76.4 measured.** Right: PE sets the pace, steps are worth what PE issues, rows and weights come in time; rivals B and E did not occur. Failed: "`turn_rows` ... 16 of them 1.74". I priced a 32x32 transpose between large ones by a row of large ones alone. Seven take 24.4 us and not 12.2, which is 12.2 of the miss. The two ways around it show the cause. "Scatter: ... 0.80" was the second, 56 x 0.10 = 5.6: a start-to-start price counts the gap that a block leaves to a block of another kind, and that gap stays. The low clock behind the transposes, three times 1.6 less the 0.5 that lies within them, is 4.2. Together 22.0 of 22.4. The signs that the prediction named were experts 74.6 us apart at clock 1.00; they came 76.98 and 78.57 apart, the longer ones at 0.98.
- **Ahead of the routing, 0 forecast, +7.4.** No step had it. I read the diff for instructions and not for addresses. That the addresses do it is shown in both directions; why 64 bytes off gives back only part is not.
- **Routing, +3 forecast, -3.7.** Failed: "I put `tops` at 0". It came 38.6 us behind the reciprocal instead of 43.8: the embedding took 11.3 us and not 13, at full clock throughout, and the transposes were over sooner. The rank count kept that clock too, 3.2 us, so there was no tie: ACT's chain, of the 5 us that I gave it, ended last and set `tops`. From `tops` on it was 19.3 us against my 21. A second step did not hold, the value of the move: I had 13 us more work of PE here, covered by its waits, and at the end no more than the 3.85 for POOL's w_lo, as the embedding products "were no cost there". That speaks of the kernel before, where they ran under the squares and the root. By embed_back they take 8.5 us in the routing of the changed kernel and would take 8.7 at its end. Rival D: POOL took 1.54 us for the first gather, under DVE's selects, and 0.95 for later ones, so 0.6 us and not 5. By the prediction's own sign of D, a wait for rows in the first expert only, a trace of it was there: PE waited 1.27 us, most of it beside DVE's `take_idx`, which ended at 1590.35. The Trainium skill (SBUF — State Buffer, "Who interferes with whom") lets such a select block POOL; if it did here, it was for 0.6 us.
- **The end, +14 forecast, +16.0.** The mechanism and nearly the size were right. From the last down unit I had the last rows at 22, the adds done at 27, the reductions at 36, the rounds left at 40 and the first product at 49 us; it was 22.4, 27.3, 38.3, 42.2 and 52.2. So the DMA steps were right in sum, in part by luck, as their parts were not: the stores landed after 2.9 us and not 4.1, the first read 4.3 us after its issue and the last four 6.3. Whether POOL's 1.24 us for each read or the bytes paced them the runs do not tell apart, as the DMA share was 0.95 to 1.01 from 2227 to 2237 us and 524 KB in 1.24 us is some 420 GB/s, as much as these engines moved at most (422 in [rows 10]). What failed is the reductions (1.86 us each), and ACT's table load of 1.28, which moved behind the total. The Trainium skill (DMA: Bandwidth & Descriptors, anatomy of one DMA on the gpsimd path) gives 2.0 + 9.6 = 11.6 us for the eight reads taken as one transfer, an estimate; from the first issue to the last scaling it was 15.1.

The range failed as the sum did: its bounds were those of the terms I had written down, nearly all for waits, and none for the price of a step on PE. With 29.8 us of cost on PE and in addresses, less 4.7 in the other stages, 2348 was reached without B or E and with 0.6 us of D. The 0.3 us by which the time lies outside says little: the same kernel took 2352.61 the second time, with the low clock in four experts instead of three.

## What to carry to other kernels

Price a small operation by a row in which it stands between the neighbours that it will have, and a removed one by the pace of its own kind; on TensorE, put operands of one height together, as one change costs 0.13 us and a row of them also the clock. When a diff adds or removes a buffer, compare the start addresses of all tiles behind it: 32 bytes cost 7 to 15 us in the kernel before. Before moving work into a stage, look for a wait of the same engine that is as long as the work; here it was 14.6 us for 11.3, and neither the old place nor the new one used it.

## What the runs showed of the hardware

- Moving operands of 128x512 that begin on an odd multiple of 32 bytes: 395 ns instead of 389 a product, 0.2333 instead of 0.2265 us from start to start. With 64 bytes instead of 32, somewhat more than half of the difference went.
- A change between operands of 128 and 32 rows on TensorE: 0.12 to 0.13 us. A change from 128 to 32 columns at 128 rows: none seen, 0.44 and 0.43 us for four.
- The granted clock fell to half for 2 to 4 us at the end of such a row of transposes, in three to six of seven experts in the five profiles of such kernels, about 1.6 us each; in the 14 of rows_grouped and rest_full it never did.
- Indirect DMAs from POOL: 0.93 to 0.99 us of POOL each and 0.30 between them, landing 4.3 us (the first) to 6.3 us (the last four) after issue for 128 rows of 4 KB in a queue of eight, with the DMA engines full.
- Leaving the rounds took DVE 3.50 to 3.57 us in all sixteen profiles. TensorE stood 4.88 us there in grouped_sums_on_pe, and the profile names nothing that it waited for.
